# First stage of a hybrid decoder layer: four staging buffers for V, another order of the products, and 2 KB load packets

### Which function is being tuned?

```python
def in_projection(x, w_in):
    u = jnp.einsum('btd,de->bte', x, w_in)            # 1024 -> 7 x 512 columns
    q_a, k_a, v_a, q_r, k_r, v_r, g_r = jnp.split(u, offs, axis=-1)
...
def layer(x):
    o_att = mix_dilations([dilated_branch_prompt(q_a, k_a, v_a, w, d, rel_bias) for w, d in DILATIONS])
    o_ret, st = retention_prompt(rotary(q_r, pos), rotary(k_r, pos) * DK_RET ** -0.5, v_r)
    mix = jnp.einsum('bte,ed->btd', concat(o_att, retention_output(o_ret, g_r)), w_out)
    x1 = layernorm(ALPHA * x + mix)
    return layernorm(ALPHA * x1 + jnp.square(jax.nn.relu(x1 @ w_up)) @ w_down)
```

### What does the change do?

V has four staging buffers in place of two; the two new ones lie in the space of the sample tokens' gate. The column of ones is written once for each buffer in V tiles 0 to 3 and again in 16 to 19, and stays. `first_plan()` puts each V tile between retention tiles (groups 1 to 3) or between K and Q products (groups 4 to 7), and distributes the far pairs otherwise. The flips begin at group 2 and follow a K, Q or retention V product. The loads of w_in, x groups and far pairs are issued with max_dma_last_dim=4096. The last tap loads wait for the last far tile.

```diff
--- before.py
+++ after.py
@@ -81,26 +81,32 @@
         return retained(far[2 * i:2 * i + 2]) + [("load_far", i + 2)]
 
     first += dense("kT", 0) + dense("v", 0) + [("norm", ("kT", 0))] + dense("kT", 1) + [("table", 0), ("table", 1)]
-    first += dense("v", 1) + [("table", 2), ("table", 3), ("mask", 0), ("norm", ("kT", 1))]
-    first += retained(near[0:4]) + [("load_x", 2)] + pair() + retained(near[4:8]) + [("load_x", 3)] + pair()
+    v1 = dense("v", 1)
+    for t in range(4):
+        first += [v1[t]] + retained(near[t:t + 1]) + [[("table", 2)], [("table", 3), ("mask", 0)], [("norm", ("kT", 1))], []][t]
+    first += [("load_x", 2)] + retained(near[4:6]) + pair() + retained(near[6:8]) + [("load_x", 3)]
     for g in (2, 3):
-        first += dense("kT", g) + pair() + dense("v", g) + [("norm", ("kT", g))]
-        first += retained(near[4 * g:4 * g + 4]) + [("load_x", g + 2)] + pair()
+        k, v = dense("kT", g), dense("v", g)
+        first += k[0:2] + pair() + k[2:]
+        for t in range(4):
+            first += [v[t]] + retained(near[4 * g + t:4 * g + t + 1])
+            if t == 1:
+                first.append(("norm", ("kT", g)))
+        first += [("load_x", g + 2)] + pair()
     for g in range(4, 8):
-        first += dense("kT", g)[0:4]
-        if g > 4:
-            first.append(("norm", ("qT", g - 1)))
-        first.append(("squares", ("kT", g)))
-        if len(kept) < 13:
-            first += pair()
-        first += dense("qT", g)[0:4] + [("norm", ("kT", g)), ("squares", ("qT", g))]
-        if len(kept) < 13:
-            first += pair()
-        first += dense("v", g)
+        k, q, v = dense("kT", g), dense("qT", g), dense("v", g)
+        for t in range(4):
+            first += [k[t]]
+            if t == 1 and g > 4:
+                first.append(("norm", ("qT", g - 1)))
+            if t == 3:
+                first.append(("squares", ("kT", g)))
+            if t != 2 and len(kept) < 13:
+                first += pair()
+            first += [q[t], v[t]]
+        first += [("norm", ("kT", g)), ("squares", ("qT", g))]
         if g < 7:
             first.append(("load_x", g + 2))
-        if len(kept) < 13:
-            first += pair()
         if len(kept) == 13 and ("kv", NHALO - 1) not in first:
             first += [("kv", NHALO - 2), ("state", NHALO - 2), ("kv", NHALO - 1), ("state", NHALO - 1)]
     assert len(kept) == 13 and len(tiles) == NHALO
@@ -111,9 +117,9 @@
     flips, n = [], 0
     for k, (what, x) in enumerate(first):
         flips.append((what, x))
-        if what == "unit" and x == ("kT", 4, 0):
+        if what == "unit" and x == ("kT", 2, 0):
             n = 1
-        elif n and n <= 24 and what == "unit" and x[0] in ("kT", "qT", "v"):
+        elif n and n <= 24 and what == "unit" and x[0] in ("kT", "qT", "vr"):
             flips.append(("flip", n - 1))
             n += 1
     first = flips
@@ -277,8 +283,9 @@
     v_st = [ay.get(VROW, BF16) for _ in range(2)]
     v_f2 = [ay.get(512, F32) for _ in range(2)]
     k_f2 = [ay.get(512, F32) for _ in range(2)]
-    th_s = ay.get(512, F32)
-    g_s = ay.get(512, BF16)
+    gate_space = ay.get(1536, BF16)
+    th_s, g_s = gate_space[:, 0:1024].bitcast(F32), gate_space[:, 1024:1536]
+    v_st += [gate_space[:, 0:VROW], gate_space[:, 528:528 + VROW]]
     samp_space = ay.get(2048, F32)
     qrot_f, krot_f, v_f, sq_f = [samp_space[:, 512 * i:512 * (i + 1)] for i in range(4)]
     k_f4 = k_f2 + [v_f, sq_f]
@@ -398,7 +405,7 @@
     s_ro = sem("ret_out")
     s_ost = sem("ret_out_copied")
     s_Sb = sem("state_bf16")
-    s_vw = [sem("v_stored%d" % i) for i in range(2)]
+    s_vw = [sem("v_stored%d" % i) for i in range(4)]
     s_vpo = [sem("vp_stored%d" % i) for i in range(2)]
     s_kTo = [sem("kT_stored%d" % i) for i in range(4)]
     s_yrw = [sem("gated_stored%d" % i) for i in range(2)]
@@ -495,8 +502,8 @@
             elif what == "v":
                 m = u[1]
                 e.wait_ge(s_eva, act_after[u])
-                e.wait_ge(s_one, m + 1)
-                e.dma_start(out=VV.ap()[m * 128:(m + 1) * 128, :], in_=v_st[m % 2]).then_inc(s_vw[m % 2], 16)
+                e.wait_ge(s_one, min(m + 1, 4) if m < 16 else min(m - 11, 8))
+                e.dma_start(out=VV.ap()[m * 128:(m + 1) * 128, :], in_=v_st[m % 4]).then_inc(s_vw[m % 4], 16)
                 if m >= 16:
                     i = m - 16
                     e.wait_ge(s_evd, dve_after[u])
@@ -527,9 +534,9 @@
                 e.wait_ge(s_flip, x + 1)
                 hankel(e, x + 4)
         for s in range(2):
-            e.wait_ge(s_vw[s], 16 * 16)
             e.wait_ge(s_vpo[s], 16 * 8)
         for s in range(4):
+            e.wait_ge(s_vw[s], 16 * 8)
             e.wait_ge(s_kTo[s], 16 * 4)
         e.wait_ge(s_sqw, 64)
         e.wait_ge(s_out, 32)
@@ -662,9 +669,9 @@
             m = u[1]
             if m >= 16:
                 e.wait_ge(s_evd, dve_after[u])
-            if m >= 2:
-                e.wait_ge(s_vw[m % 2], 16 * (m // 2))
-            va = v_st[m % 2].rearrange("p (h d) -> p h d", h=8)
+            if m >= 4:
+                e.wait_ge(s_vw[m % 4], 16 * (m // 4))
+            va = v_st[m % 4].rearrange("p (h d) -> p h d", h=8)
             ins = e.activation(out=va[:, :, 0:64], in_=src.rearrange("p (h d) -> p h d", h=8), func=AF.Copy)
         elif what == "vr" and u[1] == P_SAMP:
             e.wait_ge(s_kTo[2], 16 * 4)
@@ -677,6 +684,9 @@
         else:
             if u[1] >= P_OWN + 1:
                 e.wait_ge(s_evd, dve_after["gate", u[1] - 1])
+            if u[1] == P_SAMP:
+                for k in (2, 3):
+                    e.wait_ge(s_vw[k], 16 * 8)
             ins = e.activation(out=th_s if u[1] == P_SAMP else th, in_=src, func=AF.Tanh, scale=0.5)
         ins.then_inc(s_eva, 1)
 
@@ -817,9 +827,11 @@
         what, p = u[0], u[1]
         if what == "v":
             m = p
-            if m >= 2:
-                e.wait_ge(s_vw[m % 2], 16 * (m // 2))
-            va = v_st[m % 2].rearrange("p (h d) -> p h d", h=8)
+            if m % 16 >= 4:
+                return
+            if m >= 16:
+                e.wait_ge(s_vw[m % 4], 16 * (m // 4))
+            va = v_st[m % 4].rearrange("p (h d) -> p h d", h=8)
             e.tensor_copy(out=va[:, :, 64:65],
                           in_=vtab[:, m:m + 1].unsqueeze(1).broadcast_to([128, 8, 1])).then_inc(s_one, 1)
         elif what in ("qr", "kr"):
@@ -845,7 +857,7 @@
 
     def pool_first(e, own):
         def load_cols(j):
-            e.dma_start(out=wj[j].rearrange("p c n -> p (c n)"), in_=w_in[j]).then_inc(s_winj[j], 16)
+            e.dma_start(out=wj[j].rearrange("p c n -> p (c n)"), in_=w_in[j], max_dma_last_dim=4096).then_inc(s_winj[j], 16)
 
         def load_x(g):
 
@@ -854,12 +866,12 @@
             if g == 8:
                 e.dma_start(out=xg[0][:, 0, :, :].rearrange("p c t -> p (c t)"), in_=xst).then_inc(s_xg[0], 16)
             else:
-                e.dma_start(out=xg[g % 2].rearrange("p s c t -> p (s c t)"), in_=xgrp[g]).then_inc(s_xg[g % 2], 16)
+                e.dma_start(out=xg[g % 2].rearrange("p s c t -> p (s c t)"), in_=xgrp[g], max_dma_last_dim=4096).then_inc(s_xg[g % 2], 16)
 
         def load_far(i):
             if i >= 2:
                 e.wait_ge(s_pj, place["vr", far_at[2 * i - 3]] + 1)
-            e.dma_start(out=xfar[i % 2].rearrange("p s c t -> p (s c t)"), in_=xpair[i]).then_inc(s_xfar[i % 2], 16)
+            e.dma_start(out=xfar[i % 2].rearrange("p s c t -> p (s c t)"), in_=xpair[i], max_dma_last_dim=4096).then_inc(s_xfar[i % 2], 16)
 
         def load_taps(ks):
             for k in ks:
@@ -893,6 +905,7 @@
                 elif x == ("kT", 6, 3):
                     load_taps(range(4, 8))
                 elif x == ("kT", 7, 3):
+                    e.wait_ge(s_pj, place["vr", far_at[-1]] + 1)
                     load_taps(range(8, 12))
             elif what == "load_far" and x < 13:
                 load_far(x)
@@ -1179,8 +1192,8 @@
                 yield u, a - 8 * k, b - 8 * k
 
 
-    s_vt = s_vw + s_vpo + s_kTo + s_hank[0:2]
-    vt_count = [256, 256, 128, 128] + [64] * 4 + [96] * 2
+    s_vt = s_vw + s_vpo + s_kTo
+    vt_count = [128] * 6 + [64] * 4
     s_wd = sem("w_down_in")
     s_sco = sem("att_scores")
     s_exp = sem("att_exps")
```

### Where does the old version spend its time?

How to read it: one execution, slowest core, us unless ns; L and a number is a source line. 1 busy time by engine, 2 the same in 40 slices (tenths; PEclk the granted TensorE clock), 3 DMA queues, 4 the chain that set the end, 5 groups by cost and what they waited for, 6 DMA issues and landing times.

```text
span 1296.7 us, 22280 instructions; the slowest of 8 cores (1281.6 to 1296.7 us)
## 1 busy us (share of the span) xinstructions
PE 1077.5 (83%) x6982; PEld 540.5 (42%) x6982; DVE 526.4 (41%) x1169; ACT 387.9 (30%) x615; POOL 532.3 (41%) x656
## 2 busy tenths in 40 slices
PE   3789866679858998998544599989998999989995
PEld 1255433344334554554322244444444444445342
DVE  0043232234475888888733102740265015810122
ACT  1112222223113666777621332113211322123100
POOL 2054432122102576667623474217621671236332
PEclk9899998889958999999656799999999999989998
DMA  9945766876416567775789697128721781138001
GB/s 157 157 89 99 131 122 107 156 115 134 118 51 160 129 148 165 164 166 153 150 178 222 131 152 131 50 74 134 134 79 61 133 152 65 49 69 143 1 33 49
DMA packets 75872, 152.83 MB, mean 118 GB/s; under 512 B 10508, under 2 KB 37896, under 8 KB 72816
## 3 DMA queue, kind: packets, MB, share of 16 engines
q0 software_dynamic: 20160, 74.27, 36.6%
q1 hardware_dynamic: 53288, 68.74, 18.7%
q10 hardware_dynamic: 2312, 8.41, 1.6%
HBM read 189.98 MB, written 35.66 MB: 174 GB/s over the span
## 4 chain that ended last, share of the span: by engine, by line
PE 63%; DMA 13%; DVE 7%; POOL 6%; issue 6%; ACT 3%; SPq 1%; POOLq 1%; DVEq 0%; ACTq 0%
PE pp L1728 17%; PE pp L1703 16%; PE pp L585 11%; PE pp L561 5%; DMA VV<-arenaY 4%; PE pp L1676 3%; DMA arenaY<-FSC 3%; PE pp L1287 2%; DMA arenaZ<-ln2b 2%; DMA arenaX<-w_in 2%; DMA vp<-arenaY 1%; PE pp L1717 1%; DVE arenaY L752 1%; POOL arenaY L1963 1%; POOL arenaY L836 1%
## 5 line engine op out<-in xcount | busy, mean ns | idle before, releaser
L585 PE MATMUL pp<-arenaX,arenaY 128*128 128x512 bf16 (+2 forms) x1080 | 245.5, 373 | 7.0 <-ACT arenaY L668 2.9
L1703 PE MATMUL pp<-arenaY 128*128 128x512 bf16 x1024 | 233.7, 387 | 9.9 <-ACT arenaY L1783 9.3
L1728 PE MATMUL pp<-arenaX,arenaY 128*128 128x512 bf16 x1024 | 223.1, 379 | 0.0
L1963 POOL TENSOR_TENSOR arenaY<-arenaY 128x512 bf16<-128x512 f32 x128 | 132.4, 1035 | 129.4 <-ACT arenaY L1800 128.4
L1703 PEld LDWEIGHTS pp<-arenaY 128*128 128x128 bf16 x1024 | 99.0, 99 | 128.3 <-issue 19.4
L1728 PEld LDWEIGHTS pp<-arenaX,arenaY 128*128 128x128 bf16 x1024 | 99.6, 98 | 118.5 <-issue 0.4
L585 PEld LDWEIGHTS pp<-arenaX,arenaY 128*128 128x128 bf16 x1080 | 97.3, 99 | 119.4 <-issue 29.8
L1364 ACT ACTIVATE arenaX<-pp,negm 128x1024 bf16<-128x1024 f32 x96 | 106.9, 1114 | 97.6 <-PE pp L1287 91.0
L1800 ACT ACTIVATE arenaY<-pp 128x512 f32<-128x512 f32 x128 | 76.4, 597 | 163.0 <-PE pp L1703 124.3
L561 PE MATMUL pp<-arenaY,arenaX 128*128 128x512 bf16 x384 | 94.6, 403 | 29.7 <-DMA arenaX<-w_in 22.2
L836 POOL TENSOR_TENSOR arenaY<-arenaY 128x256 bf16<-128x256 f32 (+4 forms) x76 | 46.8, 615 | 170.8 <-DVE arenaY L752 169.3
(11 more groups left out here) (208 smaller groups left out, 1400.0 us busy)
## 6 DMA issues: line engine op xcount, KB each, us to landing
arenaY<-w_up POOLq DMA_DIRECT2D x64, 512.0 KB, 6.3
arenaX<-VV SPq DMA_DIRECT2D x69, 130.0 KB, 4.4
arenaY<-xgrp POOLq DMA_DIRECT2D x8, 1024.0 KB, 11.8
arenaX<-w_down POOLq DMA_DIRECT2D x8, 1024.0 KB, 10.2
arenaX<-w_in POOLq DMA_DIRECT2D x7, 1024.0 KB, 24.7
arenaX<-xpair POOLq DMA_DIRECT2D x13, 512.0 KB, 11.9
arenaZ<-xo SPq DMA_DIRECT2D x10, 512.0 KB, 5.1
y_p<-arenaZ ACTq DMA_DIRECT2D x10, 512.0 KB, 2.7
```

What stands on the lines that cost most here:

```text
L585: ins = e.matmul(out[:, c0:512], lhsT=x_t[:, c, :], rhs=wj[j][:, c, c0:512], start=c == 0, stop=c == 7)
L1703: ins = e.matmul(ps[use % 4], lhsT=wup[rk % 4][:, k % 2, c, :], rhs=x1T[:, c, :], start=c == 0, stop=c == 7)
L1728: ins = e.matmul(ps[use % 4], lhsT=hT[:, c, t * 128:(t + 1) * 128], rhs=wdn[:, c, half * 512:(half + 1) * 512], start=c == 0, stop=c == 31)
L1963: e.tensor_tensor(out=hT[:, k, :], in0=relu_t[hk % 2], in1=relu_t[hk % 2], op=ALU.mult).then_inc(s_hT, 1)
```

### What were the times without the change?

| What | Value |
|---|---|
| Time, median of 3 runs | 1295.26 us |
| Time of the profiled execution | 1298.3 us |
| Span of its slowest core (core 3) | 1296.7 us |
| Spans of the 8 cores | 1281.6 to 1296.7 us |
| TensorE busy with products | 1077.5 us, 83% |
| ScalarE, VectorE, GpSimd busy | 387.9, 526.4, 532.3 us |
| DMA: packets, bytes | 75872, 152.83 MB |
| Queue of the cast loads (software_dynamic) | 20160 packets, 74.27 MB, 36.6% of 16 engines |

### Faster or slower?

The edit saved 3.3% of the run time.

The changed kernel took 1257.88 us (median of 4 executions, 1255.88 to 1258.55); the kernel before, measured again with it, 1303.04 us (median of 4). The ratio is 0.9672, with a 95% interval of 0.9586 to 0.9758. One execution of the kernel before, at 1379.01 us, was disturbed; it counts in that median and is left out of the ratio, which rests on the other three (1294.44, 1295.26 and 1310.82 us). The spans of the eight cores run from 1229.8 to 1256.5 us (before: 1281.6 to 1296.7); the profile is of core 1, the slowest.

A forecast was written before the change was run, and what follows sets the result against it. TensorE was taken to set the first stage's pace while often running dry. 33 us of waits back and 8 us from the clock, against 8 us of new waits, gave net 33 us less: 1262 us, range 1245 to 1284 us.

The forecast's parts named there:

- three quarters: First stage: the share of TensorE's 44.5 us of waits expected back, 33 us.
- Waits of TensorE given back: First stage: waits for Hankel loads 22.8, ScalarE's flip copy 14.8 and V copies 6.9 us; 33 of 44.5 us back.
- Clock: First stage, stretches around the waits: granted clock 0.81 and 0.84 against 1.00 without a wait; 8 us counted back.
- New waits: First stage: retention tiles asked for sooner, far tile pairs closer together in groups 4 to 6; 8 us against the gain.
- The cause that was half wrong: First stage: 14.8 and 6.9 us waits share ScalarE's V copies, held 39.5 us by VV stores, 44.4 us by VectorE.
- 28 of 32 small writes of ones: V staging: these writes go as the store wait leaves ScalarE and GpSimd; no time of their own given.
- a longer run of work between two of them: The 24 flips move from groups 4 and 5 to 2 and 3, each after more work; no separate size.
- the strongest way to lose: Halved load packets: each byte a fifth dearer, transfer share 0.84 reaches 1.0, TensorE waits for x tiles; near 1310 us.

### Why was the prediction right, and where one of its reasons was not?

**Main cause of the measured outcome.** The gain lies in the first stage, which ends 43.6 us earlier as a mean over the cores (346.8 to 303.2 us), while the three stages behind it change by less than 2 us each. Most of it comes from the new order of the products and the new place of the flips (the small products that turn bias tiles): with these two alone the kernel took 1271.2 us against 1301.6, a ratio of 0.9772 (0.9746 to 0.9798), which is 30 us, and the first stage ended 32.8 us earlier. The whole change has a ratio of 0.9672 (0.9586 to 0.9758). Putting back the flips alone cost 14 us, putting back the order alone 16 us (17 and 20 by the ratios to the kernel before). Most of the rest goes to the small load packets: with order, flips and small packets the ratio was 0.9722 (0.9689 to 0.9755) and the first stage ended at 302.1 us as a mean. That step is as large as the noise in the time (the two intervals just overlap) and clear in the first stage and in the mean span of the cores (0.9757 of that before, then 0.9683). Order and flips were not run one without the other in the kernel before.

**Size.** 1262 us was predicted, within 1245 to 1284, and 1257.88 us was measured. As a gain that is 33 us predicted, and 37 us measured from the same 1295.26 us, or 43 by the ratio of 0.9672. The closeness is in part luck: "three quarters" of the waits had no working behind it, and one of the mechanisms that was to give them back was not the one that did (below).

**Waits of TensorE given back.** The prediction took three waits, 44.5 us on the slowest core before, and expected 33 us of them back. On the slowest core after, 5.3 us of them are left, so 39.2 us came back: 32.3 at the flips and 6.9 at the V copies, which is 88%, not three quarters. Another 5 us came from smaller waits that weren't in the sum, 3.5 of them at the bias table products.

**Clock.** 8 us were expected from running at the higher of TensorE's two levels (2.4 GHz against 1.2) for more of the time. The view of windows over the first stage behind the first weights, the slowest core before and after:

```profile
22.00:347.00 325.00, 266.54 (x1528) 134.06 (x1528) 99.07 (x264) 74.32 (x154) 89.78 (x194) 0.92 0.68 127
```

```profile
24.00:306.00 282.00, 257.71 (x1528) 132.64 (x1528) 99.65 (x264) 74.04 (x154) 87.33 (x166) 0.96 0.82 144
```

The first column after the length is TensorE's busy time: the same 1528 matmuls took 8.8 us less, and the granted clock rose from 0.92 to 0.96. The Trainium skill, page "TensorE: Matmul & The Clock Gate", part "The HAM clock gate", calls the throttled clock the default, which activity lifts; the trace agrees: before, right behind an idle time of 11.61 us, a product of 8 matmuls took 3.43 us, and the next one 1.89.

**New waits.** 8 us were set against the gain. On the slowest core they were 10.7 us (far tiles 4.9, an x group 4.0, later weights 1.8), and the first weights came 1.9 us later than on the slowest core before; the mean over the cores is 6.2 and 1.5 us. That is the right kind and about the right size. The sum then closes: 39.2 + 5.0 + 8.8 - 10.7 - 1.9 = 40.4 us, where the sample stage's first product moved from 351.4 to 310.5 us, 40.9 us.

**The cause that was half wrong.** The prediction said that the flips' wait for ScalarE (14.8 us) and the products' wait for V copies (6.9 us) share one cause, ScalarE standing behind stores of the bfloat16 V rows (VV) with two staging buffers, and that four buffers take this off. For the 6.9 us, which lie before 54 us, this holds: ScalarE had stood 10.78 and 5.57 us for VV stores just before, and with the four staging buffers alone these waits were gone on every core (7.2 us as a mean before). Order and flips alone left 6.3 us of them; with the small packets added, and still two buffers, 0.1 us was left.

For the 14.8 us the runs say otherwise. At the two waits that make nearly all of it (8.00 and 6.62 us) VectorE had been standing for a store of the float32 V rows (vp), 9.51 and 8.20 us, 24.3 us in all over the stage, and ScalarE behind VectorE. With the four staging buffers alone, ScalarE's wait for VV stores fell from 39.5 to 9.2 us, but VectorE's for vp stores rose from 24.3 to 38.0 us, the flips still waited 13.1 us for ScalarE, and the kernel gained 11 us (1290.5 against 1301.6). With the staging put back in the changed kernel it took 1260.6 us, 3 us more than the change (6.5 by the ratios), which these runs do not tell from nothing.

What takes this wait off TensorE is the order: with the flips back at their old place and the new order kept, together with buffers and packets, 0.2 us of it was there; with four buffers alone 12.0 us (means over the cores). In groups 4 to 7 a V tile now has a K and a Q product between itself and the next, so one late copy holds one of the four banks and not all in turn. Both kinds of waits behind it shrink without a further buffer: with order and flips alone ScalarE's for VV stores went from 35.8 to 17.3 us and VectorE's for vp stores from 25.7 to 15.4, as means over the cores. VectorE's waits for vp stores are still 14.8 to 19.1 us on seven cores of the changed kernel (none on the slowest), yet TensorE waited at most 2.5 us for V copies on any core. With the order alone put back, the flips staying early, no flip waited for ScalarE, but the same wait stood at the next products: VectorE waited 28.7 us for vp stores and TensorE 13.3 us for V copies, although four staging buffers were there. That the two buffers of vp set this wait is read from the traces; no run gave vp more of them. The kernel before had both numbers in one line, ScalarE's 39.5 us for the store and 44.4 us for VectorE; the prediction gave both and followed only the first.

The prediction also had 28 of 32 small writes of ones go. It is 24: the trace counts 32 before and 8 after. The sum has no term for them.

**Flips.** The prediction put their gain down to a longer run of work between two of them. That is part of it. With the flips put back in groups 4 and 5, all else changed, the waits at them were 18.2 us as a mean instead of 4.7, and a Hankel load (a tile of the bias table, 64 KB) took 9.9 us to land instead of 6.1, as a median on the slowest core. In the kernel before the median was 6.2 us in the same groups; there the longest landing, 21.7 us against 13.4 after, goes with the waits. Moving the flips also takes them out of the stretch where K and V rows are stored in float32. And the small packets help here too: at the new place the waits were 11.3 us with large packets (order and flips alone) and 4.8 us with small ones. How much is spacing and how much the quieter transfer engines was not separated.

**Packets.** The prediction gave the small packets no gain, a term of the sum left at nothing without a reason, and named their price, a fifth more time for each byte, as the strongest way to lose. The price was a small part of that: for the same 26.03 MB in the first 300 us the loads took 58.8% of the transfer engines with small packets and 56.3% with large ones, 4% more. Putting the packets back alone made the kernel slower, 1271.0 us, and with them added to order and flips alone the ratio went from 0.9772 to 0.9722 and the end of the first stage from 314.0 to 302.1 us. The longest landing of a VV store was 21.4 to 22.7 us with the packets put back and 12.1 to 15.3 us with the small ones. The loss that the small packets do bring is at the very start, 2.7 us until the first weights. In the mean span of the cores they are worth 6 us (1253.4 against 1247.5); in the time, which the slowest core sets, 13 us. The spans of the eight cores lie further apart with the large packets (29.5 to 41.7 us between fastest and slowest, against 15.6 to 26.7), which is where the two numbers part; with three executions over 11 us, and the changed kernel measured apart from them, neither size is settled.

The parts don't add up one by one: order and flips alone bring 30 us, staging alone 11, and yet the staging can be taken out of the changed kernel for 3 (6.5 by the ratios). The buffers, the packets and the order all act on the waits of the same V tiles and flips, so each counts for less behind another. Between order and flips alone and the whole change lie 11 us of the first stage. Small packets without the staging give all of it (314.0 to 302.1 us). Four buffers with large packets give 8 us of it in the one profiled execution (305.8 us), but nothing in the time: 1271.0 against 1271.2 us, ratios 0.9804 and 0.9772 with intervals that overlap.

### What carries over to other kernels?

Where an engine's row says that it waited for another engine's copy, follow that copy's own idle time, and then the next one's, until a transfer or a product stands there: buffers added at another link moved most of the wait here and gained 11 us where the whole change gained 43. When two stores of the same tile have buffers of their own, a deeper ring for one is held by the other, and spreading the tiles over the list of work relieved both here without any space. Small loads that are wanted often (here 24 Hankel tiles, 64 KB each, in four buffers) belong in a stretch where the transfer engines are quiet and between long runs of other work; moving them to such a stretch was worth 14 us here, the two reasons together. And where large loads run beside such small transfers, the packet size of the large ones is worth a try: it was the second part of this gain.

### What did the runs show of the hardware that was not expected?

The size of the packets of one queue changed how late another queue's small stores landed: with load packets of 4.1 KB on average in the first 300 us, instead of 1.9 KB, the longest landing of a VV store was 21.4 to 22.7 us on the eight cores instead of 12.1 to 15.3, at nearly the same share of the transfer engines for the loads (56.3% and 58.8%). With two staging buffers it was 15.6 to 17.8 us with the large packets and 10.0 to 15.0 with the small ones, so with large packets it counts, too, how many stores may be under way. Eight cores with the same program end up to 41.7 us apart with the large packets put back, 15.6 to 26.7 us in the changed kernel, and which core is the slowest changes: core 1 in one execution of the changed kernel and core 5 in three.
